# Interleaved heads in attention and another order of the first loads, in a two-layer decoder trunk on one core

### What is the reference?

```python
D_MODEL, SEQ, N_HEADS, HEAD_DIM, BLOCK_Q, D_FF, N_EXPERTS, TOP_K = 1024, 256, 16, 64, 128, 2816, 8, 2

h = rms_norm(x, g_mix[0])
c_gate, val, b_gate = jnp.split(h @ a_w_in, 3, axis=-1)
x = x + (b_gate * conv3(c_gate * val)) @ a_w_out          # causal, depthwise
x = x + swiglu(rms_norm(x, g_ffn[0]), ffn_w_gu, ffn_w_down)

def stick_breaking_attention(q, k, v):
    for blk in range(seq // BLOCK_Q):
        t0 = blk * BLOCK_Q
        t1 = t0 + BLOCK_Q
        ...
        z = jnp.einsum('bqhd,bshd->bhqs', qb, kb) * scale
        causal = s_idx < t_idx
        log_1m_beta = jnp.where(causal, jax.nn.log_sigmoid(-z), 0.0)
        suffix = lax.cumsum(log_1m_beta, axis=3, reverse=True) - log_1m_beta
        attn = jnp.where(causal, jnp.exp(jax.nn.log_sigmoid(z) + suffix), 0.0)
        outs.append(jnp.einsum('bhqs,bshd->bqhd', attn.astype(vb.dtype), vb))

k, v = split(rms_norm(x, g_kv) @ w_kv)
x = x + stick_breaking_attention(rms_norm(x, g_mix[1]) @ b_w_q, k, v) @ b_w_o
x = x + moe_swiglu(rms_norm(x, g_ffn[1]), ...)            # gates from the two largest router logits
out = rms_norm(x, g_final)
```

### What does the change do?

x is loaded before all else, in two loads of 512 columns for all tokens, each with its own semaphore; the four loads of gains and taps are issued by ScalarE instead of SyncE. TensorE runs 6 products of ident by ident into an unused part of bank 7 before it waits for the gains, transposes each column half of x as it lands, and runs 6 more such products behind the gains' transpose and the quarters. In attention, the products of the two heads of a pair alternate in scores and in weighted_values instead of one head following the other.

```diff
         def _(sp):
...
-            row = 0
-            for src in (g_mix.rearrange("a (k p) -> (a k) p", p=P), g_ffn.rearrange("a (k p) -> (a k) p", p=P),
-                        g_kv.rearrange("(k p) -> k p", p=P), conv_w[0].rearrange("a (k p) -> (a k) p", p=P)):
-                n = src.shape[0]
-                sp.dma_start(raw[row:row + n, 8 * UNIT:8 * UNIT + P], src).then_inc(vec_in, 16)
-                row += n
-            for t in range(TT):
-                sp.dma_start(x[:, t], x_in[0, t * P:(t + 1) * P, :]).then_inc(x_in_s, 16)
-
+            for h in range(2):
+                sp.dma_start(x[:, :, 512 * h:512 * h + 512],
+                             x_in[0].rearrange("(t p) n -> p t n", p=P)[:, :, 512 * h:512 * h + 512]).then_inc(
+                    x_half_in[h], 16)
...
         def _(act):
...
+            row = 0
+            for src in (...):                      # the four sources of before
+                n = src.shape[0]
+                act.dma_start(raw[row:row + n, 8 * UNIT:8 * UNIT + P], src).then_inc(vec_in, 16)
+                row += n
...
             act.wait_ge(const_done, 1)
-            act.wait_ge(x_in_s, 16 * TT)
...
+            def keep_warm(n):
+
+                for _ in range(n):
+                    pe.matmul(ps[:, 7, P:2 * P], ident[:, :], ident[:, :], start=True, stop=True)
+
             pe.wait_ge(ident_done, 1)
+            keep_warm(6)
             pe.wait_ge(vec_in, 64)
             pe.transpose(ps[:, 7, 0:64], vrows, ident[0:64, 0:64]).then_inc(vecT_ps, 1)
 
-            pe.wait_ge(x_in_s, 16 * TT)
-            for q in FIRST_QUARTERS:
+            for n, q in enumerate(FIRST_QUARTERS):
+                if n % 2 == 0:
+                    pe.wait_ge(x_half_in[n // 2], 16)
                 transpose_quarter(q)
+            pe.wait_ge(vecT_done, 1)
+            keep_warm(6)
...
             def scores(c):
...
+                rows = [slice(HD * h, HD * (h + 1)) for h in range(2)]
+                bank = [Z_BANK[c] + h for h in range(2)]
                 for h in range(2):
-                    rows = slice(HD * h, HD * (h + 1))
-                    bank = Z_BANK[c] + h
-                    pe.matmul(ps[:, bank, 0:SEQ], kT[rows, c, 0:P], qT[rows, c, 0:SEQ], start=True, stop=False,
+                    pe.matmul(ps[:, bank[h], 0:SEQ], kT[rows[h], c, 0:P], qT[rows[h], c, 0:SEQ], start=True, stop=False,
                               skip_group_check=True)
-                    pe.matmul(ps[:, bank, SEQ:SEQ + P], kT[rows, c, P:SEQ], qT[rows, c, P:SEQ], start=False,
+                for h in range(2):
+                    pe.matmul(ps[:, bank[h], SEQ:SEQ + P], kT[rows[h], c, P:SEQ], qT[rows[h], c, P:SEQ], start=False,
                               stop=False, skip_group_check=True)
-
-                    last = pe.matmul(ps[:, bank, :].rearrange("p (b n) -> p b n", b=4)[:, 0:4:2, :], ident_r,
+                for h in range(2):
+
+                    last = pe.matmul(ps[:, bank[h], :].rearrange("p (b n) -> p b n", b=4)[:, 0:4:2, :], ident_r,
                                      drop[:, :, :], start=False, stop=False, skip_group_check=True)
                 last.then_inc(z_done, 1)
...
             def weighted_values(c):
...
-                for h in range(2):
-                    rows = slice(HD * h, HD * (h + 1))
-                    cols = slice((2 * c + h) * HD, (2 * c + h + 1) * HD)
-                    pe.matmul(ps[rows, Z_BANK[c], 0:SEQ], vtok[:, 0, cols], wpart[c % 2][:, h, 0:SEQ], start=True,
-                              stop=False, skip_group_check=True)
-                    last = pe.matmul(ps[rows, Z_BANK[c], P:SEQ], vtok[:, 1, cols], wpart[c % 2][:, h, SEQ:384],
-                                     start=False, stop=True, skip_group_check=True)
+                for b in range(2):
+                    for h in range(2):
+                        rows = slice(HD * h, HD * (h + 1))
+                        cols = slice((2 * c + h) * HD, (2 * c + h + 1) * HD)
+                        last = pe.matmul(ps[rows, Z_BANK[c], P * b:SEQ], vtok[:, b, cols],
+                                         wpart[c % 2][:, h, SEQ * b:SEQ + P * b], start=(b == 0), stop=(b == 1),
+                                         skip_group_check=True)
                 last.then_inc(o_done, 1)
```

More of the change, by code:

```diff
@@ L243, in trunk @@
         half_used = sem("half_used")
-        x_in_s, vec_in, rw_in, gr_in, gf_in, out_s = (
-            sem("x_in"), sem("vec_in"), sem("rw_in"), sem("gr_in"), sem("gf_in"), sem("out_s"))
+        x_half_in = [sem("x_half_in0"), sem("x_half_in1")]
+        vec_in, rw_in, gr_in, gf_in, out_s = (
+            sem("vec_in"), sem("rw_in"), sem("gr_in"), sem("gf_in"), sem("out_s"))
         ident_done, const_done = sem("ident_done"), sem("const_done")
@@ L460, in conv_high @@
                                ACT.Copy).then_inc(ch_done, 1)
+            row = 0
+            for src in (g_mix.rearrange("a (k p) -> (a k) p", p=P), g_ffn.rearrange("a (k p) -> (a k) p", p=P),
+                        g_kv.rearrange("(k p) -> k p", p=P), conv_w[0].rearrange("a (k p) -> (a k) p", p=P)):
+                n = src.shape[0]
+                act.dma_start(raw[row:row + n, 8 * UNIT:8 * UNIT + P], src).then_inc(vec_in, 16)
+                row += n
             for h in range(2):
```

### Where does the old version spend its time?

The page is one execution under the profiler, slowest core; times in us unless marked ns, Lnnn a source line. Parts: engine busy times, 40 slices in busy tenths (PEclk is TensorE's granted clock), DMA queues, the critical chain, the costliest instruction groups (busy, mean ns, idle before and its releaser), DMA issues.

```text
span 1252.4 us, 19183 instructions
## 1 busy us (share of the span) xinstructions
PE 1220.8 (97%) x5994; PEld 1017.0 (81%) x5994; DVE 1008.0 (80%) x1154; ACT 853.3 (68%) x1030; POOL 9.1 (1%) x28
## 2 busy tenths in 40 slices
PE   6999999999999889999999999999999999999996
PEld 6997888887988778888888888888888887887885
DVE  6776555556647579899899899989989989989987
ACT  5335444445546557887787787877878878878876
POOL 1000000000000100000000000000000000000000
PEclk9999999999999979999999999999999999999998
DMA  7763655576520689999999999999999999999980
GB/s 227 229 218 112 202 190 188 181 275 194 174 96 1 207 307 339 367 340 350 365 347 348 365 345 352 365 353 335 366 358 336 356 367 334 362 363 338 351 297 33
DMA packets 267393, 351.75 MB, mean 281 GB/s; under 512 B 11812, under 2 KB 238180, under 8 KB 267364
## 3 DMA queue, kind: packets, MB, share of 16 engines
q1 hardware_dynamic: 267364, 351.38, 82.6%
HBM read 350.29 MB, written 1.05 MB: 281 GB/s over the span
## 4 chain that ended last, share of the span: by engine, by line
PE 93%; DVE 3%; ACT 2%; issue 1%; DMA 0%; DVEq 0%; ACTq 0%; SPq 0%
PE ps L1084 28%; PE ps L1086 28%; PE ps L1085 28%; PE ps L1180 2%; PE ps L1415 1%; DVE wlo L675 1%; ACT whi L432 1%; PE ps L1441 1%; PE ps L1442 1%; PE ps L1406 1%; PE ps L1423 1%; PE ps L1161 1%; PE ps L1312 0%; PE ps L1327 0%; DMA x<-in_x 0%
## 5 line engine op out<-in xcount | busy, mean ns | idle before, releaser
L675 DVE TENSOR_TENSOR wlo<-raw,whi 128x1024 fp32r<-128x1024 f32 x664 | 795.1, 1222 | 161.0 <-ACT whi L432 138.2
L432 ACT ACTIVATE whi<-raw 128x1024 fp32r<-128x1024 f32 x664 | 696.2, 1060 | 260.7 <-PE ps L1086 254.1
L1084 PE MATMUL ps<-whi,hT_hi 128*128 128x512 f32 x912 | 365.4, 401 | 0.8 <-DVE hT_lo L707 0.8
L1086 PE MATMUL ps<-whi,hT_lo 128*128 128x512 f32 x912 | 357.6, 392 | 0.0
L1085 PE MATMUL ps<-wlo,hT_hi 128*128 128x512 f32 x912 | 356.7, 391 | 0.0
L1086 PEld LDWEIGHTS ps<-whi,hT_lo 128*128 128x128 f32 x912 | 172.0, 189 | 37.1
L1084 PEld LDWEIGHTS ps<-whi,hT_hi 128*128 128x128 f32 x912 | 172.1, 189 | 34.4 <-issue 0.8
L1085 PEld LDWEIGHTS ps<-wlo,hT_hi 128*128 128x128 f32 x912 | 172.5, 189 | 33.5
L1084 PE MATMUL ps<-whi,actT_hi 128*128 128x512 f32 x440 | 175.6, 399 | 0.0
L1086 PE MATMUL ps<-whi,actT_lo 128*128 128x512 f32 x440 | 172.0, 391 | 0.0
L1085 PE MATMUL ps<-wlo,actT_hi 128*128 128x512 f32 x440 | 171.4, 390 | 0.0
(11 more groups left out here) (200 smaller groups left out, 886.2 us busy)
## 6 DMA issues: line engine op xcount, KB each, us to landing
raw<-in_moe_w_gu SPq DMA_DIRECT2D x358, 512.0 KB, 5.8
raw<-in_moe_w_down SPq DMA_DIRECT2D x176, 512.0 KB, 5.7
raw<-in_ffn_w_gu SPq DMA_DIRECT2D x44, 512.0 KB, 4.7
raw<-in_a_w_in SPq DMA_DIRECT2D x24, 512.0 KB, 5.0
raw<-in_ffn_w_down SPq DMA_DIRECT2D x22, 512.0 KB, 3.8
raw<-in_w_kv SPq DMA_DIRECT2D x16, 512.0 KB, 9.7
raw<-in_a_w_out SPq DMA_DIRECT2D x8, 512.0 KB, 9.0
raw<-in_b_w_q SPq DMA_DIRECT2D x8, 512.0 KB, 4.2
```

What stands on the lines that cost most here:

```text
L432: act.activation(whi[:, ring(at)], slot(s)[:, h * HALF:(h + 1) * HALF], ACT.Copy).then_inc(hi_done, 1)
L675: dve.tensor_tensor(wlo[:, ring(at)], slot(s)[:, h * HALF:(h + 1) * HALF], whi[:, ring(at)], ALU.subtract).then_inc(lo_done, 1)
L1084: pe.matmul(to, left[0], right[0], start=first, stop=False, skip_group_check=True)
L1086: return pe.matmul(to, left[1], right[0], start=False, stop=last, skip_group_check=True)
```

### What were the times without the change?

| | before |
|---|---|
| median of 3 runs | 1254.36 us (1252.23 to 1257.21) |
| the profiled execution | 1254.62 us, span 1252.4 us |
| TensorE busy | 1220.8 us, 97% |
| VectorE busy | 1008.0 us, 80% |
| ScalarE busy | 853.3 us, 68% |
| HBM read | 350.29 MB, mean 281 GB/s |
| chain that ended last | TensorE 93%, VectorE 3%, ScalarE 2% |

### Faster or slower?

The edit hardly moved the run time (-0.43%).

| | before | changed |
|---|---|---|
| median | 1254.36 us (1251.82 to 1257.21, 5 runs) | 1248.52 us (1247.91 to 1249.73, 5 runs) |
| ratio to before | | 0.9957, 95% interval 0.9939 to 0.9974 |
| the profiled execution | 1254.62 us, span 1252.4 us | 1249.29 us, span 1247.5 us |
| TensorE busy | 1220.8 us | 1213.3 us |
| first real product of TensorE | 12.87 us | 13.46 us |

By the ratio the kernel became 5.4 us faster (0.43% of 1254.36), with an interval of 3.3 to 7.7 us. The table, read from the starts of the same instructions in both traces, shows where: up to the first scores the changed kernel is 0.5 us behind, from there to the values of the last pair it gains 5.6 us, and it keeps 4.9 to the end.

A forecast was written before the change was run, and what follows sets the result against it. Both places lie ahead of the long expert stage that TensorE bounds, so savings there should reach the end: about 3 us at the start plus about 4.5 in attention, 7.5 off 1254.4, giving 1247 us, range 1242 to 1252.

The forecast's parts named there:

- the start: Before the first product: x issued first brings TensorE's first real product from 12.87 us to near 10, about 3 us saved.
- the values: Attention, weighted values: adjacent products on different 64-row halves can overlap, 0.2 us less per pair.
- attention: Alternating heads: 3 times 1.2 plus 5 times 0.4, less some loss, is about 4.5 us saved.
- some loss: Attention's sum: an unsized deduction from 3 times 1.2 plus 5 times 0.4, giving about 4.5 us.
- the slow ending: Attention: idle TensorE loses its clock, some 10 us of products at half speed, about 1259 us; slower given 0.04.
- Scores: Attention, scores of a head pair: adjacent products on different 64-row halves can overlap, 1.0 us less per pair.
- What a pair's 1.0 us becomes: Attention: full 1.2 us where queries or output rows fill TensorE; middle pairs go from 4.5 to about 4.1 us.
- x's first half: Start: with x issued first, at about 0.8 us, its first column half is expected at about 4.3 us.
- the first weight unit: Start: it starts only 1.6 us sooner and may hold the first product at 10.3 us.
- The stand-in products: Start: cost nothing while TensorE waits; may save part of a microsecond if first products then run at their later pace.

The follow-up runs named there:

- the first unit alone: Changed kernel with gains and taps issued by SyncE ahead of x, later weight units issued only once the first has landed; 1248.95 us, ratio 0.9961.

### Why was the prediction right in time and wrong at the start and in the values?

**The time: inside the range, in part by luck.** Forecast were 7.5 us off (3 at the start, 4.5 in attention), 1247 us in a range of 1242 to 1252; measured were 5.4 off by the ratio (3.3 to 7.7), at 1248.52. At full clock the traces show 4.1 of attention's 4.5 and none of the start's 3, and the 10 us of the range took in what was missing. The gain of 0.43% also fell on the side (within 0.5%) to which the prediction gave the smaller chance, 0.41 against 0.55. Two of its sums do not close: attention's terms add up to 5.6, and the "some loss" that makes them 4.5 is not counted out; and 10 us lost on 1247 give 1257 for the slow ending, not 1259.

**The main cause.** The kernel became faster because the scores of a pair of heads take 1.29 us on TensorE instead of 2.29. With alternating scores and values alone, on the old start, it ran 3.8 us faster (ratio 0.9970, 0.9958 to 0.9982); with the new start alone it ran the same (0.9998, 0.9988 to 1.0009); with the whole change but the old order of the weighted values it ran as fast as the whole change (0.9957 and 0.9957). In the traces, from the first scores to the values of the last pair, kernels with alternating scores take 50.9 to 51.0 us and the kernel with the new start alone 55.1: 4.1 us.

**Scores: right.** The prediction took 1.0 us off a pair's scores because the two heads' products use different 64-row halves of the array and can overlap when they stand side by side. Measured, 1.0. The 64-row products of a pair took 0.81 us for the first head (389.41 to 390.22) and 0.84 for the second (390.54 to 391.38), 1.65 in all, and take 0.86 for both (380.59 to 381.45); the two full-row products behind them went from 0.63 to 0.43. The Trainium skill, TensorEngine Tiling (Array Packing), section Key Properties, says that different tiles can execute weight loads and products in parallel. By that rule, the trace agrees: half the time for two tiles of 64 rows. The old order had two things in the way, one head behind the other and a full-row product between them; which of them kept the heads apart was not tried by itself.

**Values: wrong, small.** The prediction took another 0.2 us a pair from the weighted values. They take 0.80 us instead of 0.81, and with their order put back nothing moved. The overlap was there already: in the old order, too, both heads' products of 256 columns (four records from 391.70 us, two for each product) start before either head's of 128 (from 392.18), though the program lists one head's two products before the other's. Their heads differ in the 64 columns of the output, and no full-row product stands between them. The row with its four records lay before the prediction, beside score rows of two.

**What a pair's 1.0 us becomes: right in sum (4.1 us, 4.5 forecast), wrong in its parts.** Forecast were 1.2 us each for three pairs where other work fills TensorE, and 0.4 for each of the other five. By the traces with the clock at full speed, the first two pairs' scores and what follows them gain 2.1 us (10.3 to 8.2 from the first scores to the first suffix sum); the next two steps gain 1.0 together; the four middle periods gain 1.0 together (18.25 to 17.22 us, 4.56 to 4.31 a pair), as TensorE now waits 0.3 to 1.3 us for VectorE's low split or copy; and the steps among the output rows gain nothing (11.75 and 11.73), since no scores are left there.

**The start: the step that failed.** The prediction had x's first half land at 4.3 us and the first real product near 10, 3 us sooner. It came at 13.46, 0.6 us later than before, and by the first scores the kernel was 0.5 us behind (0.15 behind the kernel with the old start and alternating heads, so hardly more than executions of one start differ). Three things were wrong in it:
- It took the gains as there when x is. They were issued by ScalarE up to 2.42 us while x was already under way, and their last load released TensorE only at 7.55 us; with them ahead of x again, their transpose ran at 4.5. The Trainium skill, DMA: Bandwidth & Descriptors, section Queues, rings and completion order, states that a load's semaphore increment lands only after every earlier write from the same DMA engine, across its queues. By that rule small loads beside 1 MB of x are not there before x is, and the trace agrees: x's halves at 5.1 and 6.6 us, the gains at 7.5. Whether their place beside x or their issue by ScalarE made them late was not separated.
- It took x's landing too early. The two column halves landed 4.4 and 5.4 us after their issue, at 5.1 and 6.6; forecast was 3.5 after issue. Under the same order of issue, whole rows of x had both landed by 7.2 us, and column halves at 6.6 and 8.0.
- It sized the first weight unit too small. It named that unit as a possible limit, at 10.3 us, without a working. In every trace the first real product came 2.35 to 2.40 us after ScalarE's first weight split (10.52 and 12.87 before, 11.11 and 13.46 changed), and the split needs the unit landed. The unit landed at 10.3 us before; issued 1.5 us sooner it landed at 9.9. An estimate from these numbers is a first product at 12.2 with all else ready: 0.7 us sooner than before, where 3 were forecast. With the gains ahead of x again x was transposed from 6.7 us on, but the unit, now behind four small loads, was issued 1.6 us later than in the changed kernel, landed at 11.3, and the first real product came at 13.7; it landed at 11.2 even with no other load queued behind it. What the gains won in that order, the weights behind them lost.

**The stand-in products: right that they cost nothing, and they bring nothing.** The prediction allowed the stand-ins, the products of ident by ident that TensorE runs while it waits, part of a microsecond. Without them the kernel took 1249.34 us (0.9964, 0.9951 to 0.9977) and the first scores stood at 357.3, as with them. In all runs, fast or slow products at the start, TensorE then waits until 21.8 to 22.6 us for the second weight unit, held by ScalarE, and the first scores start 346.2 to 346.3 us after ScalarE's first weight split (10.52 and 356.79 before, 11.11 and 357.31 changed, 11.24 and 357.5 with the first unit alone).

**The slower ending: did not happen.** The prediction's strongest way to a slower end was a fall of TensorE's clock in attention once it idles there. TensorE was busy 8.72, 7.70 and 8.95 us of the three stretches of 10 us from 370 to 400, with a granted clock of 1.00 in each.

**What stays open.** The profiled executions differ by 1.5 us through a fall of the granted clock (0.83 in the mean from 360 to 370 us) in that of the kernel before, so a difference of two traces is not the gain. No other kernel's trace has that fall, neither the old order of the scores on the new start nor the new order on the old start; whether the kernel before has it each time, and so how much of the measured gain it is, stays open. Whether the new start brings some tenths of a microsecond is not settled: the five kernels with it and the alternating scores had ratios of 0.9957 to 0.9964, the one without it 0.9970, with intervals that overlap, and up to the first scores no trace shows a gain. Not tried were the scores head after head without the full-row product between them, the gains issued by SyncE behind x, and the first weight unit issued ahead of x's second half.

### What carries over to other kernels?

Where two products use different halves of the rows of the array, put them side by side in TensorE's program, with full-row products behind both and not between; here this reordering alone took 1.0 us of 2.3 off each pair. Look first whether they overlap already: the values did, and their reordering brought nothing. Count the gain per step by what else must be ready: a pair now has 3.4 us of work on TensorE (0.80, 1.29 and 1.29), but the middle pairs still take 4.3, as VectorE and ScalarE pass them on no faster. And before moving a load forward at the start, write down when each of the operands of the first product lands, small ones and the first weights included; moving one ahead pays only up to the next, and pushes back the issue of those behind it.

### What did the runs show of the hardware?

- Small loads issued beside a large one from another queue (32 KB in all, up to 2.42 us) were there only at 7.55 us; the same loads issued ahead of it by SyncE were used at 3.77 us, or at 4.5 behind the stand-ins.
- x as two loads of 512 columns took 4.1 to 4.2 and 5.1 to 5.2 us from issue to landing (two traces), as two loads of whole rows 3.3 to 3.5 and 4.2 to 4.4 (two traces), issued at the same times behind the same small loads.
- In the old order of the values (one head's products of 256 and 128 columns, then the other's) the four records of 256 columns start ahead of all those of 128 (391.70 and 392.18 us), and a pair takes 0.81 us, as with the heads alternating (0.80).
- The pace of TensorE's first products, 0.12 or 0.21 us apart, varied between the profiled executions, with and without stand-ins: without them it was 0.12 from the first (the changed kernel less its stand-ins), 0.21 for the first thirteen (the kernel before), or 0.12 for eight products, 0.21 until 17.7 us and 0.12 again (alternating heads on the old start); with them it was 0.12, and once 0.21 until 17.1 us. The granted clock from 10 to 15 and from 15 to 20 us was 0.92 and 0.74 in the third of these and 0.87 and 0.79 in the last, but 1.00 in the kernel before. The time did not follow the pace.
